# Router logits per token tile inside the output projection, and a slot table from three bf16 parts, in a two-layer mixture-of-experts block

**Profile.** How to read it: one execution, slowest core, us unless ns; L and a number is a source line. 1 busy time by engine, 2 the same in 40 slices (tenths; PEclk the granted TensorE clock), 3 DMA queues, 4 the chain that set the end, 5 groups by cost and what they waited for, 6 DMA issues and landing times. The chain is left out here.

```text
span 983.7 us, 11498 instructions
## 1 busy us (share of the span) xinstructions
PE 773.0 (79%) x4652; PEld 494.4 (50%) x4652; DVE 307.1 (31%) x611; ACT 243.1 (25%) x534; POOL 135.6 (14%) x158
## 2 busy tenths in 40 slices
PE   5998988898569997777770798898489997777750
PEld 3675554586345554444430687485255554444420
DVE  4146777722511111111117804522511111111106
ACT  5244657411111111111115404411111111111102
POOL 4010112200021111010006401200021111100000
PEclk9999999999769999999995899999789999999995
DMA  9600000062959999999987300244959999999936
GB/s 331 259 1 1 0 1 1 14 265 108 403 197 418 419 420 420 419 419 421 421 369 298 86 0 17 101 183 158 417 214 415 420 419 420 421 418 422 418 133 256
DMA packets 50967, 258.78 MB, mean 263 GB/s; under 512 B 13760, under 2 KB 14816, under 8 KB 25824
## 3 DMA queue, kind: packets, MB, share of 16 engines
q1 hardware_dynamic: 41440, 241.17, 60.2%
q0 software_dynamic: 9472, 16.84, 4.8%
HBM read 251.55 MB, written 23.20 MB: 279 GB/s over the span
## 5 line engine op out<-in xcount | busy, mean ns | idle before, releaser
L1510 PE MATMUL bank<-WE,T 128*64 128x256 f32 x1408 | 163.1, 388 | 28.1 <-DMA WE<-in_w_expert_gate_dram 13.3
L1510 PEld LDWEIGHTS bank<-WE,T 128*64 128x64 f32 x1408 | 106.6, 140 | 91.2 <-issue 33.4
L1099 DVE TENSOR_TENSOR T<-bank,T 128x256 f32<-128x256 f32 x32 | 13.6, 425 | 272.1 <-ACT T L806 272.1
L1523 PE MATMUL bank<-WE,T 128*64 128x512 f32 x352 | 80.4, 598 | 16.2 <-ACT T L813 14.6
L535 POOL DMA_INDIRECT expert_rows<-T,SIDX x32 | 32.2, 1005 | 410.9 <-DVE T L1106 410.9
L1510 PE MATMUL bank<-WIN,T 128*64 128x256 f32 x640 | 72.4, 381 | 19.7 <-DMA WIN<-in_w_expert_gate_dram 10.7
L806 ACT ACTIVATE T<-bank 128x256 f32<-128x256 f32 x32 | 12.3, 385 | 261.0 <-PE bank L1510 261.0
L1510 PEld LDWEIGHTS bank<-WIN,T 128*64 128x64 f32 x640 | 47.5, 137 | 48.2 <-issue 18.1
L1106 DVE COPY T<-bank 128x512 f32<-128x512 f32 x32 | 22.1, 692 | 134.2 <-PE bank L1523 134.2
L526 POOL DMA_INDIRECT HT<-xn_rows,GIDX x32 | 32.7, 1021 | 177.2 <-DVE GIDX L1086 162.0
L1523 PEld LDWEIGHTS bank<-WE,T 128*64 128x64 f32 x352 | 25.4, 136 | 56.0 <-issue 37.6
(11 more groups left out here) (275 smaller groups left out, 1194.5 us busy)
## 6 DMA issues: line engine op xcount, KB each, us to landing
WE<-in_w_expert_gate_dram SPq DMA_DIRECT2D x44, 1024.0 KB, 22.9
WE<-in_w_expert_up_dram SPq DMA_DIRECT2D x44, 1024.0 KB, 24.2
WE<-in_w_expert_down_dram SPq DMA_DIRECT2D x44, 1024.0 KB, 24.7
WIN<-in_w_expert_gate_dram SPq DMA_DIRECT2D x20, 1024.0 KB, 25.2
WIN<-in_w_expert_up_dram SPq DMA_DIRECT2D x20, 1024.0 KB, 24.8
XN<-in_w_expert_down_dram SPq DMA_DIRECT2D x20, 1024.0 KB, 24.0
WE<-in_w_o_dram SPq DMA_DIRECT2D x2, 4096.0 KB, 26.7
xn_rows<-HT SPq DMA_DIRECT2D x8, 512.0 KB, 14.0
```

The source lines that it names most:

```text
L1510: ins = pe.matmul(out_[half(e), :], XGT[:, b, k, half(e)], units[e][:, k * FE:(k + 1) * FE], start=(k == 0), stop=(k == KD - 1))
L1523: ins = pe.matmul(bank(6 + j)[half(e), :], AT[:, k, half(e)], units[e][:, k * D + j * 512:k * D + (j + 1) * 512], start=(k == 0), stop=(k ...
```

**Old kernel.**

| | us |
|---|---|
| median of 3 runs | 988.48 (988.06 to 989.27) |
| the profiled execution, its own time | 985.5 |
| span of its profile | 983.7 |
| PE / PEld busy | 773.0 / 494.4 |
| DVE / ACT / POOL busy | 307.1 / 243.1 / 135.6 |
| mean granted TensorE clock | 0.939 |

**Reference program.**

```python
x = x + jnp.concatenate([mix, xa], axis=-1) @ w_o[i]          # x: 512 x 1024
t = rmsnorm(x, g_ffn[i])
lg = t @ w_rg + b_rg                                           # 4 groups
pg = softmax(lg); g_sel = argmax(lg); gate_g = pg[g_sel]
le = (t @ w_re + b_re).reshape(-1, 4, 8)[g_sel]                # 8 experts of the group
pe = softmax(le); top_p, top_i = top_k(pe, 2)
wts = gate_g * top_p / sum(top_p)
eid = g_sel * 8 + top_i
y = sum over the two chosen e of wts * ((silu(t @ w_gate[e]) * (t @ w_up[e])) @ w_down[e])
x = x + y
```

**Modification.** The router logits are made tile by tile inside the output projection. After the first half of tile t, TensorE turns the rows of tile t - 1 (with the residual, not normalised, without gain) into two banks, ScalarE and VectorE copy a half each, and after the second half eight matmuls (128 tokens by 36) give its logits. The norm's factor is a scalar per token, so one VectorE instruction multiplies by it and adds the bias afterwards; the gain is multiplied into the router weights once, on GpSimd. Router weights of both layers are loaded at the start. The normalised rows of the first three tiles are issued to DRAM ahead of the second slot's weights, and the last after its first part. On VectorE the choice of both experts is three wide instructions, ranks are picked for both experts at once, and the token weights and spare-round counts come after the indices. The slot table is made in bf16 from three parts, each exact: the tile's offset minus 512, the lane, and the half's offset; GpSimd makes them. The first two give `GIDX`; the third is added in the same bank and gives `SIDX`. Core of the diff (empty lines, moved views and removed steps such as the copy of the logits left out):

```diff
@@ -230,11 +231,12 @@
         O1 = view(T, 544, NT, PER_GROUP)
         O2 = view(T, 576, NT, PER_GROUP)
-        RH = view(T, 1792, 2, NT * 2, E).rearrange("p j (t v) e -> p j t v e", v=2)
-        A1, A2 = (RH[:, j, :, 1, :] for j in range(2))
-        RO = view(T, 2304, 2, NT * P).rearrange("p j (t s) -> p j t s", t=NT)
+        A12 = view(T, 1344, 2 * NT, E)
+        O12 = view(T, 608, NT, PER_GROUP)
+        RH = T[:, 1856:2240].bitcast(BF16).rearrange("p (v c e) -> p v c e", v=3, c=2 * NT)
+        RO = T[:, 2240:2752].bitcast(BF16).rearrange("p (c s) -> p c s", c=2 * NT)
         POS = view(T, 896, NT, E)
-        PM = view(T, 1024, NT, E)
+        PM = view(T, 1600, 2 * NT, E)
         AB = T[:, 1152:1152 + NT * E // 2].bitcast(BF16).rearrange("p (t e) -> p t e", t=NT)
         small = view(T, 1280, 64)
         CF = view(T, 1536, ROUNDS * PAIRS)
...
@@ -310,6 +312,13 @@
             sp.dma_start(w_q.rearrange("p k n -> p (k n)"), feat(w_uq[0])).then_inc(sem("w_qkv_in"), 16)
             sp.dma_start(w_out[0], w_o[0].rearrange("(k p) n -> p k n", p=P)).then_inc(sem("w_out_in"), 16)
+            for l in range(2):
+                sp.dma_start(WR[:, l, :, 0:GROUPS], w_router_group[l].rearrange("(p k) n -> p k n", p=P))\
+                    .then_inc(sem("wr_in"), 16)
+                sp.dma_start(WR[:, l, :, GROUPS:], w_router_expert[l].rearrange("(p k) n -> p k n", p=P))\
+                    .then_inc(sem("wr_in"), 16)
+                sp.dma_start(GN[:, 3 + l, :], g_ffn[l].rearrange("(p k) -> p k", p=P)).then_inc(sem("wr_in"), 16)
+
             sp.wait_ge(sem("pool_step"), 1)
             for l in range(2):
                 sp.dma_start(slot_dram[l].rearrange("(p n) a -> p (n a)", p=P), INV).then_inc(sem("slot_cleared"), 16)
...
@@ -342,22 +346,23 @@
                     sp.wait_ge(sem("mix_T"), 2 * KD)
                 for kind in range(3):
                     load(l, 0, kind)
-                if l == 1:
-                    sp.dma_start(gfin, row(g_final).to_broadcast([P, D])).then_inc(sem("gfin_in"), 16)
-
+
+                def rows(t):
+                    sp.wait_ge(sem("xn"), TILES[2 * l + 2] + t + 1)
+                    sp.dma_start(xn_dram[l][t * P:(t + 1) * P, :], rows2[:, t, :]).then_inc(sem("xn_out"), 16)
+
+                for t in range(NT - 1):
+                    rows(t)
                 sp.wait_ge(sem("o_full"), 2 * NT * (l + 1))
                 load(l, 1, 0)
+                rows(NT - 1)
                 load(l, 1, 1)
-                for t in range(NT):
-                    sp.wait_ge(sem("xn"), TILES[2 * l + 2] + t + 1)
-                    sp.dma_start(xn_dram[l][t * P:(t + 1) * P, :], rows2[:, t, :]).then_inc(sem("xn_out"), 16)
                 load(l, 1, 2)
-                load(l, 2, 0)
-                load(l, 2, 1)
-
-                sp.wait_ge(sem("xn_out"), 16 * NT * (l + 1))
-                sp.wait_ge(sem("router_full"), 2 * l + 1)
-                load(l, 2, 2)
+                for kind in range(3):
+                    load(l, 2, kind)
+                if l == 1:
+                    sp.wait_ge(sem("router_full"), NT * 2)
+                    sp.dma_start(gfin, row(g_final).to_broadcast([P, D])).then_inc(sem("gfin_in"), 16)
                 for i in range(RING, PAIRS):
                     sp.wait_ge(sem("gu_full"), PAIRS * l + i - RING + 1)
                     load(l, i, 0)
...
@@ -513,11 +527,18 @@
             for l in range(2):
-                pool.wait_ge(sem("router_full"), 2 * l + 1)
+                gather_bound = pool.to_reg(S - 1)
+                scatter_bound = pool.to_reg(2 * S - 1)
+
+                pool.wait_ge(sem("chosen"), l + 1)
+                c = tile_of.rearrange("p (c a) -> p c a", a=1)
+                pool.tensor_tensor(RH[:, 0], A12, wide(c, P, 2 * NT, E), ALU.mult).then_inc(sem("slot_values"), 1)
+                pool.tensor_scalar(RH[:, 1], A12, lane[:, 0:1], None, ALU.mult).then_inc(sem("slot_values"), 1)
+                c = half_of.rearrange("p (c a) -> p c a", a=1)
+                pool.tensor_tensor(RH[:, 2], A12, wide(c, P, 2 * NT, E), ALU.mult).then_inc(sem("slot_values"), 1)
+
                 pool.wait_ge(sem("gidx_ready"), 2 * l + 2)
                 pool.wait_ge(sem("xn_out"), 16 * NT * (l + 1))
-                gather_bound = pool.to_reg(S - 1)
-                scatter_bound = pool.to_reg(2 * S - 1)
                 def gather(i):
                     g, b = PAIRS * l + i, i % 4
...
@@ -634,6 +655,11 @@
                         .then_inc(sem("squares"), 1)
                     act.wait_ge(sem("var"), TILES[n] + t + 1)
                     act.activation(stat[:, 8 + t:9 + t], stat[:, 4 + t:5 + t], ACT.Sqrt).then_inc(sem("root"), 1)
+                    if n in (2, 4):
+                        act.wait_ge(sem("xT_full"), NT * (n - 2) + 2 * t + 1)
+
+                        wait(act, "router_full", NT * (n // 2 - 1) + t)
+                        act.activation(XT[n // 2 - 1][:, 0:4, :], bank(0, 4, P), ACT.Copy).then_inc(sem("xT_act"), 1)
             def norm_turned(n):
...
@@ -967,23 +985,49 @@
                 dve.tensor_tensor(lo[:, c, :], w[:, c, :], W_HI[:, c, :].bitcast(F32), ALU.subtract)\
                     .then_inc(sem("w_lo"), 1)
+            def logits_scaled(l, t):
+
+                dve.wait_ge(sem("router_full"), NT * l + t + 1)
+                if t == 0 and l == 0:
+                    dve.wait_ge(sem("constants"), 4)
+                    dve.wait_ge(sem("small_in"), 16 * 7)
+                dve.scalar_tensor_tensor(out=LG[:, t, :], in0=bank(6 + t % 2)[:, 0:NR], scalar=stat[:, 12 + t:13 + t],
+                                         in1=bias_r[:, l, :], op0=ALU.mult, op1=ALU.add).then_inc(sem("lg_ready"), 1)
+
             def residual(l):
+                n = 2 * l + 2
                 for t in range(NT):
                     for j in range(2):
                         dve.wait_ge(sem("o_full"), 2 * NT * l + 2 * t + j + 1)
                         part = X[:, t, j * 512:(j + 1) * 512]
                         dve.tensor_tensor(part, bank(2 + (2 * t + j) % 4), part, ALU.add).then_inc(sem("o_added"), 1)
-                    norm_tile(2 * l + 2, t)
+                    dve.wait_ge(sem("squares"), TILES[n] + t + 1)
+                    dve.tensor_scalar(stat[:, 4 + t:5 + t], stat[:, t:t + 1], 1.0 / D, EPS, ALU.mult, ALU.add)\
+                        .then_inc(sem("var"), 1)
+                    dve.wait_ge(sem("root"), TILES[n] + t + 1)
+                    r = stat[:, 12 + t:13 + t]
+                    link(dve.reciprocal(r, stat[:, 8 + t:9 + t]))
+                    if t >= 1:
+                        logits_scaled(l, t - 1)
+
+                    def turned_half():
+                        dve.wait_ge(sem("xT_full"), 2 * (NT * l + t) + 2)
+                        wait(dve, "router_full", NT * l + t)
+                        dve.tensor_copy(XT[l][:, 4:8, :], bank(1, 4, P)).then_inc(sem("xT_dve"), 1)
+
+                    if t == NT - 1:
+                        turned_half()
+                    if t == 0:
+                        dve.wait_ge(sem("gain_in"), 16 * (l + 1))
+                    dve.scalar_tensor_tensor(out=rows2[:, t, :], in0=X[:, t, :], scalar=r, in1=gain, op0=ALU.mult,
+                                             op1=ALU.mult).then_inc(sem("xn"), 1)
+                    if t < NT - 1:
+                        turned_half()
+                logits_scaled(l, NT - 1)
             def router(l):
-                dve.wait_ge(sem("router_full"), 2 * l + 2)
-                if l == 0:
-                    dve.wait_ge(sem("constants"), 4)
-                    dve.wait_ge(sem("small_in"), 16 * 7)
-                logits = bank(3, NT, NR)
-                b = bias_r[:, l, :].rearrange("p (a n) -> p a n", a=1)
-                link(dve.tensor_tensor(LG, logits, wide(b, P, NT, NR), ALU.add))
+                dve.wait_ge(sem("lg_ready"), NT * (l + 1))
                 def col(at, n=1):
                     return small[:, at:at + NT].rearrange("p (t a) -> p t a", a=1)
...
@@ -1023,34 +1062,50 @@
                 link(dve.tensor_tensor(SEL, SEL, wide(col(0), P, NT, PER_GROUP), ALU.subtract))
                 first_of(SEL, PER_GROUP, O2)
-                for o, a in ((O1, A1), (O2, A2)):
-                    for t in range(NT):
-                        g = OG[:, t, :].rearrange("p (g a) -> p g a", a=1)
-                        j = o[:, t, :].rearrange("p (a j) -> p a j", a=1)
-                        ins = dve.tensor_tensor(a[:, t, :].rearrange("p (g j) -> p g j", g=GROUPS),
-                                                wide(g, P, GROUPS, PER_GROUP), wide(j, P, GROUPS, PER_GROUP), ALU.mult)
+                link(dve.tensor_tensor(O12, O1, O2, ALU.add))
+
+                def chosen(o, a):
+
+                    g = OG.rearrange("p t (g a) -> p t g a", a=1).to_broadcast([P, NT, GROUPS, PER_GROUP])
+                    j = o.rearrange("p t (a j) -> p t a j", a=1).to_broadcast([P, NT, GROUPS, PER_GROUP])
```

(176 more changed lines are left out.)

30 lines of the change are left out of this document (9 added, 21 removed).

**After the run.** Run time went down by 1.7%.

The kernel after takes 971.13 us (968.95 to 972.15), the kernel before beside it 988.27 us (987.06 to 989.27): a ratio of 0.9825, interval 0.9809 to 0.9841. The profiled execution took 968.95 us, with a span of 967.1 us. That is 17.1 us less; the prediction had 972 us.

What follows compares the result with a forecast made beforehand. The weight stream was taken to set the time from the output projection's end to each expert stretch's end. Its restart moving from 291 to 283 us gives about 8 us a layer, 16 in all: 972 us, range 965 to 980.

Steps and rivals of the forecast that it cites:

- the change gains what it closes of the holes: Weight stream ahead of the first expert products: idle stretches sum to 11.5 + 10.5 = 22 us; closing them is the gain.
- its sum by the restart: Weight stream after its hole: restart moves from 291 to 283 us, about 8 us a layer, 16 in all.
- The work inserted in the projection: TensorE ahead of the projection's last full bank: transposes and logit matmuls make the stream start some 6 us later.
- The split: TensorE inside the projection: 24 transposes take 3.9 us, 16 small logit matmuls 2 to 3 us.
- The price of at most 0.23 us for one: TensorE inside the projection: each small logit matmul takes at most 0.23 us, like the f32 table matmuls.
- The ring full at 281 us: Weight loads, layer 0: start 6 us later, less 3.8 us for rows sent earlier; full at about 281 instead of 278.5.
- Logits at 250, indices at 260 us: Router, layer 0: about 6 us from projection to logits, then about 10 us to indices; before, 257.1 and 270.1.
- The first product at 283 us: First expert product, layer 0: indices at 260, the old 20.5 us, plus 2 to 4 us for competing gathers.
- That the gathers would pay for company: Gathers before the first products: competing with saturated loads adds 2 to 4 us.
- The other side, nothing closed and 991 us: Stream start costs its full 6 us a layer, gathers land 10 us late: about 991 us; slower had chance 0.07.

**Why the prediction was right.**

The prediction said 972 us, with 965 to 980; the kernel takes 971.13 us, 17.1 us less than before, where 16 were forecast.

**The main cause.** In both layers the weight loads had a hole ahead of the first expert products: the ring's three slots were full, and no slot came free until the first pair's gate and up products were done, for 12.0 and 10.9 us of idle DMA time, in stretches that otherwise run at about 420 GB/s to their end. The change brings the first product of layer 0 from 290.6 to 280.9 us, just as the ring fills, and the holes shrink to 0.5 and 0.2 us. That is 22.2 us back. It costs 12.8 us, since the turns and logits inside the projection lengthen it from 38.1 to 44.5 us in each layer and the loads start that much later, and 3.1 MB of rows that leave earlier, at 418 GB/s, give 7.5 us back. The balance, 16.9 us, stands against 18.0 us by which the spans of the two layers are shorter. The same account, with the holes and projections read from each trace, agrees within 2.6 us with the layer spans of all six variants run. One term is in neither the prediction nor this account: the change also moves the load of the final norm's gain, 0.5 MB, into the stream of layer 1, an estimated 1.3 us at 418 GB/s. With it the balance is 15.6 us; no run has that move alone. The prediction's sentence that the change gains what it closes of the holes leaves the later start of the stream out; its sum by the restart, from 291 to 283 us, has it.

**It is the later of two points, shown from both sides.** Putting 1.5 MB of row transfers per layer back into the stream made the layer spans of the kernel after, where no hole is left, 4.2 and 4.7 us longer, and the kernel 7.4 us slower. The same edit cost 0.7 and 1.9 us of the spans and 2.8 us of the time in a kernel with the old slot table, where 7.2 us of hole were there to take it. By the timed runs alone the two costs can't be told apart (6.9 and 4.2 us by the ratios to the kernel before, with intervals that overlap); the difference rests on one trace of each kernel. A second reading of the traces is tighter: from the first expert product to the layer's end it takes 224.2 to 224.4 us in each of the ten layers that have a hole, whatever stands before, and 228.4 and 230.6 us where the rows were put back without one. With a hole the first product sets the end, and without one the stream does.

**The work inserted in the projection: forecast 6 us, measured 6.4.** The split was off both ways: the 24 turns take 3.1 us instead of 3.9, and the 16 logit matmuls 3.7 us instead of 2 to 3. The price of at most 0.23 us for one held by luck, and 16 of them at that price are 3.7 us already. It was read off the old table's 3.62 us in 16 records, but those are eight matmuls of two records each, and TensorE ran at half speed then. In the kernel before, with the granted clock as the figure ahead of the DMA share:

```profile
260.00:270.00 10.00, 4.18 (x30) 3.94 (x30) 7.27 (x36) 0.20 (x1) 0.00 (x0) 0.50 1.01 426
```

So one matmul took 0.45 us at a granted clock of 0.50. At 1.00 one logit matmul, two records again, takes 0.23 us: a tile's eight take 1.87 us.

**The ring full at 281 us: measured so.** The loads run without a break to 281 us, and the DMA share dips only in the two microseconds after (0.86 and 0.77).

**Logits at 250, indices at 260 us: measured 250.65 and 259.6.** From logits to indices it takes 8.9 us instead of 13.0.

**The first product at 283 us: it came at 280.9.** This step was mis-sized, and it is why the hole closed wholly rather than nearly. The gather did land later after its issue, 8.9 us against 6.3, which is 2.6 us where 2 to 4 us were forecast. But it was issued 0.3 us after the indices instead of 1.0, the indices were 0.4 us ahead of the forecast, and from the first turn to the first product it took 12.2 instead of 13.2 us.

**That the gathers would pay for company: right.** From its issue to the first turn the first gather of a layer took 3.7 to 4.1 us with the loads over, 6.0 and 6.3 us at their tail, 8.1 to 8.9 us among them. With the slot table alone on the kernel before, the indices stood 3.8 us earlier, counted from the projection's start, and the time fell by only 4.4 us over both layers, since the landing took 2.5 us of it in each. The Trainium skill, DMA: Bandwidth & Descriptors, section "Queues, rings and completion order", says that a DMA engine takes turns between its queues a packet at a time; the trace agrees in so far as the gather (GpSimd's queue), issued at 259.9 us in the kernel after, was there for the first turn at 268.7 us, while the loads (SyncE's queue) ran on to 281 us: it didn't wait for all the loads issued ahead of it.

**The other side, nothing closed and 991 us:** this didn't come, but a near relative did. With the same small matmuls behind the projection instead of inside, the kernel took 989.87 us: TensorE's granted clock was 0.50 there, a tile's turns and logits took 6.24 us, and the logits stood at 266.2 us. The placement, not the new shape of the matmuls, makes the first part of the change worth its while. How much of that is the clock and how much the wait of each tile for the copy of the one before wasn't separated; turns and logits alone went from 2.9 to 5.4 us a tile. An estimate from the lengths of the records at the two clocks is that 9 of the 15 us by which the logits were later than in the kernel after are the slower clock.

**What stays open.** The kernel with the logits alone took 976.07 us, 1.6 us less than the holes of its trace add to the kernel after; that is within its interval. In its trace the stretch between the layers is 2.7 us shorter than in the kernel after, and no run was made on why. The spans of the two layers are 18.0 us shorter, the whole profiled span 16.6 us: the projection of layer 0 starts 0.9 us later and the stretch between the layers is 0.4 us longer, and no run was made on why.

**What to carry to other kernels.**

Where a saturated stream feeds a ring, look for the one place where it stops, and write its restart as the later of two points: ring full, and first slot free. Shorten whichever is later and no further; on the wrong side bytes moved out of the stream, an earlier start, or a shorter chain are worth only what they do for the other point (in the kernel before, the rows moved out of the stream gave 5.1 us, because the first gather then landed sooner), and the best change makes the two meet. Where the transfer that the first products wait for shares the DMA with the stream, its landing is a term of its own: issued 4.5 us earlier but among the loads, it came only 2.0 us earlier. Small dependent matmuls belong inside a long run of large ones: the same work behind the run took 6.24 us a tile instead of 2.9.

**What the runs showed of the hardware.**

- With all turns and logits behind the projection, TensorE stood at a granted clock of 0.50, 1.2 GHz, from 245 to 265 us, although it was busy for 17.1 of these 20 us (4.97 of 5 from 250 to 255 us) with turns of 128 by 128 and matmuls of 36 columns. It had been idle for 3.7 us before. In the kernel before, after a wait of 3.6 us, the clock was at 1.00 from 245 to 250 us, with turns and router matmuls of 512 columns in turn. Inside the projection the turns and small matmuls ran at 1.00.
- An indirect gather of 128 rows took 3.7 us from issue to first use on an almost idle DMA and 8.9 us in a stretch in which the DMA moved 414 GB/s.
- An f32 matmul of 128 tokens by 36 outputs is two records and took 0.23 us at a granted clock of 1.00 (eight in 1.87 us) and 0.43 us at 0.50 (eight in 3.47 us).
